# Feed-forward operand building in wider VectorE operations, and the norm's reciprocal as a power on GpSimd

### What is the reference?

```python
def rms_norm(x, g):
    xf = x.astype(jnp.float32)
    y = xf * lax.rsqrt(jnp.mean(xf * xf, axis=-1, keepdims=True) + NORM_EPS)
    return (y * g.astype(jnp.float32)).astype(x.dtype)

def swiglu(h, w_gate_up, w_down):
    gu = h @ w_gate_up
    return (jax.nn.silu(gu[..., :D_FF]) * gu[..., D_FF:]) @ w_down

for layer in range(DEPTH):
    ...
    xp = xp + yp
    xs = xs + ys
    xp = xp + swiglu(rms_norm(xp, norm_ffn[layer]), w_gate_up[layer], w_down[layer])
    xs = xs + swiglu(rms_norm(xs, norm_ffn[layer]), w_gate_up[layer], w_down[layer])
```

### What does the change do?

The operations that make differences of quarters and lows take one row tile each before. After, the buffers of quarters of adjacent row tiles are laid out at one distance from each other, and one VectorE operation covers a run of them: row tiles (0, 1) and (2, 3) in half 0, and (0, 1, 2) and (3) in half 1. Each such operation raises its semaphore by the number of its row tiles. The scaling of rows stays one operation per row tile. ScalarE's copies stay one per row tile; their wait values now name the end of the run. The order of VectorE's work changes with it. The three reciprocals of a norm become `tensor_tensor` with the power operation and an exponent of minus one on GpSimd.

```diff
+        minus_one = place("minus_one", [P, 1])
...
-        def norm_rstd(dve, s, p):
+        def norm_rstd(pool, s, p):
             b = LAST_BLOCKS[p]
             n = BLOCKS[b][1]
-            s["root"].wait(dve, p + 1)
-            dve.reciprocal(acc_sq[b][:, 0:n], root[p % 2][:, 0:n]).then_inc(s["rstd"].sem, 1)
+            s["root"].wait(pool, p + 1)
+            pool.tensor_tensor(acc_sq[b][:, 0:n], root[p % 2][:, 0:n], minus_one[:, :].to_broadcast([P, n]), ALU.pow).then_inc(s["rstd"].sem, 1)
...
-        ENDS = ((2, 3, 0, 1), (3, 2, 0, 1))
+        ENDS = ((2, 3, 0, 1), (3, 0, 1, 2))
+        RUNS = [tuple(js for js, _ in quarter_runs[h]) for h in range(2)]
...
+        def quarters_less(dve, f, h, js, out, minuend):
+
+            dst = quarter_run(h, js, out * HN, (out + 1) * HN)
+            dve.tensor_tensor(dst, quarter_run(h, js, minuend * HN, (minuend + 1) * HN), dst, ALU.subtract).then_inc(f["x_sum"].sem, len(js))
+
+        def operand_first(dve, f, h, js):
+
+            f["x_lo"].wait(dve, BEGUN[h] + js[-1] + 1)
+            f["x_sum"].wait(dve, MADE[h] + js[-1] + 1)
+            quarters_less(dve, f, h, js, 0, 1)
...
+        def operand_low(dve, f, h, phase, js):
+            last = ENDS[h].index(js[-1]) if phase == 4 else js[-1]
+            f["x_hi"].wait(dve, BEGUN[h] + 4 * phase + last + 1)
...
+            dve.tensor_tensor(operand_run(1, h, js, phase), quarter_run(h, js, lo, hi), operand_run(0, h, js, phase).bitcast(F32),
+                              ALU.subtract).then_inc(f["x_lo"].sem, len(js))
...
                 if is_first(i):
...
                     early(0)
-                    norm_rstd(dve, norm, NB - 1)
                     norm["rstd"].wait(dve, NB)
                     f["x_lo"].wait(dve, BEGUN[1])
                     operand_rows(dve, f, g, 1, 0)
                     operand_rows(dve, f, g, 1, 1)
-                    low(1, 0, 0)
                     operand_rows(dve, f, g, 1, 2)
-                    low(1, 0, 1)
                     dve.wait_ge(w_used, BEFORE[layer_of(f)] + KT)
                     operand_rows(dve, f, g, 1, 3)
-                    low(1, 0, 2)
-                    operand_first(dve, f, g, 1, 0)
-                    low(1, 0, 3)
-                    operand_first(dve, f, g, 1, 1)
...
+                    low(0, 0, 1, 2)
+                    operand_second_rows(dve, f, g, 1, 0)
+                    low(0, 3)
+                    operand_second_rows(dve, f, g, 1, 1)
+                    operand_second_rows(dve, f, g, 1, 2)
+                    operand_first(dve, f, 1, (0, 1, 2))
+                    operand_second_rows(dve, f, g, 1, 3)
+                    operand_first(dve, f, 1, (3,))
                     first_out(0)
-                    low(1, 1, 3)
...
+                    low(1, 0, 1, 2)
+                    operand_second(dve, f, 1, (0, 1, 2))
+                    low(1, 3)
+                    operand_second(dve, f, 1, (3,))
                     second_out(0)
...
-        def ffn_pool(pool, f, beside):
+        def ffn_pool(pool, f, norm, beside):
             def step(i):
+                if is_first(i):
+                    norm_rstd(pool, norm, NB - 1)
                 for c in LOW_POOL:
```

More of the change, by code:

```diff
@@ L158, in build @@
         acc_sq = [acc_all[:, c0:c0 + n] for c0, n in BLOCKS]
[L159 to L162, removed]
+        quarter_runs = [[((0, 1), at("quarter_run00", side_memory + 4128, [P, 2, 2 * HT])),
+                         ((2, 3), at("quarter_run01", stage_memory, [P, 2, 6 * HT]))],
+                        [((0, 1, 2), at("quarter_run10", side_memory + 4128, [P, 3, 2 * HT])),
+                         ((3,), at("quarter_run11", high_memory + 4096, [P, 1, 2 * HT]))]]
+        quarters = [[run[:, j - tiles[0], 0:2 * HT] for tiles, run in quarter_runs[h] for j in tiles] for h in range(2)]
         sq = [at(f"sq{j}", side_memory + 12384 + 4 * BW * j, [P, BW]) for j in range(2)]
@@ L1792, in late, with low, second_rows @@
                 late_add(dve, norm, j, order[j][0])
-            def low(phase, k):
-                operand_low(dve, f, 0, phase, k)
+            def low(phase, js):
+                operand_low(dve, f, 0, phase, js)
+            def second_rows(j):
+                operand_second_rows(dve, f, g, 0, j)
             def rows(j):
@@ L1805, in residual_dve @@
                 add(j)
-            norm_rstd(dve, norm, 0)
             norm["rstd"].wait(dve, 1)
             rest = list(range(first, TAIL - 1))
[L1809 to L1813, removed]
+            for js in RUNS[0]:
+                for j in js:
+                    operand_early(dve, f, g, j)
+                    if rest:
+                        add(rest.pop(0))
+                early_low(dve, f, js)
             add(TAIL - 1)
             sums(dve, f, "G", 0)
-            norm_rstd(dve, norm, 1)
             norm["rstd"].wait(dve, 2)
@@ L1820, in residual_dve @@
             add(TAIL)
-            low(0, 0)
+            low(0, (0, 1))
             rows(2)
-            low(0, 1)
             late(TAIL)
@@ L1826, in residual_dve @@
             rows(3)
-            low(0, 2)
-            operand_first(dve, f, g, 0, 0)
-            low(0, 3)
+            second_rows(0)
+            low(0, (2, 3))
+            second_rows(1)
+            operand_first(dve, f, 0, (0, 1))
             weight_low(0)
-            operand_first(dve, f, g, 0, 1)
-            low(1, 0)
             late(TAIL + 1)
             add(TAIL + 2)
[L1835 to L1838, removed]
+            second_rows(2)
+            second_rows(3)
+            operand_first(dve, f, 0, (2, 3))
+            low(1, (0, 1))
             weight_low(1)
@@ L1841, in residual_dve @@
             add(TAIL + 3)
[L1842 to L1845, removed]
+            operand_second(dve, f, 0, (0, 1))
+            low(1, (2, 3))
+            operand_second(dve, f, 0, (2, 3))
             weight_low(2)
[L1847 to L1850, removed]
+            low(2, (0, 1))
             late(TAIL + 3)
@@ L1853, in residual_dve @@
             weight_low(3)
-            low(2, 3)
-            low(3, 0)
-            low(3, 1)
+            low(2, (2, 3))
+            low(3, (0, 1))
             weight_low(4)
             add(TAIL + 5)
-            low(3, 2)
-            low(3, 3)
+            low(3, (2, 3))
         def residual_act(act, order, ps_free, norm, f):
@@ L1923, in residual_pool @@
             begun = [j for j in range(NB * KT) if last_use(order, j)][1] + 1
+            early = last_of_block(order, LAST_BLOCKS[0]) + 1
             if base == BASE_OUT:
@@ L1928, in residual_pool @@
                     add(j)
+                    if j == early:
+                        norm_rstd(pool, norm, 0)
             else:
@@ L1937, in residual_pool @@
                     add(j)
+                    if j == early:
+                        norm_rstd(pool, norm, 0)
+            norm_rstd(pool, norm, 1)
         SUM_ORDER = (1, 2, 5, 4)
@@ L2037, in early_high, with quarter_run, early_low @@
             act.activation(early_columns(0, j), quarters[0][j][:, HT + EARLY:2 * HT], ACT.Copy).then_inc(f["x_hi"].sem, 1)
[L2039 to L2042, removed]
+        def quarter_run(h, js, lo, hi):
+            for tiles, run in quarter_runs[h]:
+                if js[0] in tiles:
+                    return run[:, js[0] - tiles[0]:js[-1] - tiles[0] + 1, lo:hi]
+        def early_low(dve, f, js):
+            f["x_hi"].wait(dve, js[-1] + 1)
+            high, low = (X[:, 4 + js[0]:4 + js[-1] + 1, BLOCKS[2][0]:T] for X in (Xh, Xl))
+            dve.tensor_tensor(low, quarter_run(0, js, HT + EARLY, 2 * HT), high.bitcast(F32), ALU.subtract).then_inc(f["x_lo"].sem, len(js))
         def operand_rows(dve, f, g, h, j):
@@ L2047, in operand_rows, with operand_second_rows @@
             scaled(dve, f, g, h, j, quarters[h][j][:, 0:n], 0, n)
-        def operand_first(dve, f, g, h, j):
+        def operand_second_rows(dve, f, g, h, j):
             n = ready_columns(h)
             scaled(dve, f, g, h, 4 + j, quarters[h][j][:, HT:HT + n], 0, n)
-            f["x_lo"].wait(dve, BEGUN[h] + j + 1)
-            dve.tensor_tensor(quarter(h, j, 0), quarter(h, j, 1), quarter(h, j, 0), ALU.subtract).then_inc(f["x_sum"].sem, 1)
-        def operand_second(dve, f, h, j):
-            f["x_sum"].wait(dve, MADE[h] + 12)
-            f["x_lo"].wait(dve, BEGUN[h] + 4 + j + 1)
-            dve.tensor_tensor(quarter(h, j, 0), quarter(h, j, 3), quarter(h, j, 0), ALU.subtract).then_inc(f["x_sum"].sem, 1)
@@ L2062, in operand_ends @@
-        def operand_ends(dve, f, h, k):
+        def quarters_less(dve, f, h, js, out, minuend):
[5 more added lines that the diff above has]
+            quarters_less(dve, f, h, js, 0, 1)
@@ new lines, in operand_second, with operand_ends, scaled_in_run @@
+        def operand_second(dve, f, h, js):
+            f["x_sum"].wait(dve, MADE[h] + 12)
+            f["x_lo"].wait(dve, BEGUN[h] + 4 + js[-1] + 1)
```

(87 more changed lines are left out.)

### What does the profiler show before the change?

The page is one execution under the profiler, slowest core; times in us unless marked ns, Lnnn a source line. Parts: engine busy times, 40 slices in busy tenths (PEclk is TensorE's granted clock), DMA queues, the critical chain, the costliest instruction groups (busy, mean ns, idle before and its releaser), DMA issues.

```text
span 2496.7 us, 49548 instructions
## 1 busy us (share of the span) xinstructions
PE 2438.2 (98%) x18451; PEld 2243.7 (90%) x18451; DVE 1350.5 (54%) x2798; ACT 913.3 (37%) x1903; POOL 906.1 (36%) x689
## 2 busy tenths in 40 slices
PE   8999999999999999999999999999799999999999
PEld 6877776666888999999999987999799999999999
DVE  3478656776177666665403340643976666653130
ACT  5211146666234333333423351331533333333232
POOL 4234136664602222222443453425022222234443
PEclk9999999999998999999999999999999999999999
DMA  5223258775212222221634411202032222235352
GB/s 179 66 75 99 85 168 258 233 240 170 77 52 68 76 80 87 78 84 62 213 115 140 149 52 34 59 15 81 18 104 82 84 67 84 76 113 176 132 170 99
DMA packets 266612, 268.44 MB, mean 108 GB/s; under 512 B 33387, under 2 KB 175467, under 8 KB 266196
## 3 DMA queue, kind: packets, MB, share of 16 engines
q1 hardware_dynamic: 249668, 242.02, 31.7%
q10 hardware_dynamic: 16784, 24.25, 2.7%
HBM read 221.74 MB, written 44.48 MB: 107 GB/s over the span
## 4 chain that ended last, share of the span: by engine, by line
PE 69%; DVE 3%; POOL 2%; issue 1%; ACT 1%; DMA 0%; POOLq 0%; DVEq 0%; ACTq 0%
PE ps L2220 11%; PE ps L2222 11%; PE ps L2221 11%; PE ps L555 9%; PE ps L2251 7%; PE ps L2252 7%; PE ps L2253 7%; PE ps L600 1%; PE ps L602 1%; PE ps L601 1%; POOL Wl L414 1%; POOL Wh L411 1%; DVE quarters L2018 1%; POOL acc_all L503 0%; PE ps L2796 0%
## 5 line engine op out<-in xcount | busy, mean ns | idle before, releaser
L2220 PE MATMUL ps<-Xh,Rh 128*128 128x258 f32 x1408 | 401.1, 285 | 15.8 <-DVE Xl L2101 15.6
L2222 PE MATMUL ps<-Xh,Rl 128*128 128x258 f32 x1408 | 399.0, 283 | 0.0
L2221 PE MATMUL ps<-Xl,Rh 128*128 128x258 f32 x1408 | 398.3, 283 | 0.0
L2220 PEld LDWEIGHTS ps<-Xh,Rh 128*128 128x128 f32 x1408 | 267.8, 190 | 17.6 <-DVE Xl L2101 16.8
L1993 POOL TENSOR_TENSOR Rl<-raw,Rh 128x512 fp32r<-128x512 f32 x88 | 119.0, 1353 | 416.2 <-ACT Rh L1989 416.2
L2221 PEld LDWEIGHTS ps<-Xl,Rh 128*128 128x128 f32 x1408 | 267.5, 190 | 0.3
L2222 PEld LDWEIGHTS ps<-Xh,Rl 128*128 128x128 f32 x1408 | 267.1, 190 | 0.0
L1993 POOL TENSOR_TENSOR Rl<-rawu,Rh 128x512 fp32r<-128x512 f32 x80 | 108.1, 1352 | 294.2 <-ACT Rh L1989 294.2
L600 PE MATMUL ps<-Wh,Xh 128*128 128x512 f32 x512 | 202.6, 396 | 2.4 <-DVE zt L918 1.8
L602 PE MATMUL ps<-Wh,Xl 128*128 128x512 f32 x512 | 201.8, 394 | 0.0
L601 PE MATMUL ps<-Wl,Xh 128*128 128x512 f32 x512 | 201.2, 393 | 0.0
(11 more groups left out here) (378 smaller groups left out, 6993.9 us busy)
## 6 DMA issues: line engine op xcount, KB each, us to landing
raw<-in_w_gate_up SPq DMA_DIRECT2D x48, 512.0 KB, 5.3
h_dram<-xT SPq DMA_DIRECT2D x44, 516.0 KB, 3.2
rawh<-h_dram SPq DMA_DIRECT2D x88, 258.0 KB, 2.8
s<-in_w_down SPq DMA_DIRECT2D x88, 256.0 KB, 3.0
rawu<-in_w_gate_up SPq DMA_DIRECT2D x40, 512.0 KB, 5.0
kring_home<-in_cache_a_k SPq DMA_DIRECT2D x64, 256.0 KB, 3.6
ring<-in_cache_a_v SPq DMA_DIRECT2D x64, 256.0 KB, 3.6
early_raw<-in_w_down SPq DMA_DIRECT2D x44, 256.0 KB, 2.9
```

Of the source, the lines that this page charges most:

```text
L2220: nc.tensor.matmul(out, Rh[c][:, cols], xh, start=j == 0, stop=False)
L2221: nc.tensor.matmul(out, Rh[c][:, cols], xl, start=False, stop=False)
L2222: last = nc.tensor.matmul(out, Rl[c][:, cols], xh, start=False, stop=j == 3)
```

### How fast was the old version?

| | |
|---|---|
| time, median of 3 runs | 2498.61 us (2497.76 to 2498.89) |
| the profiled execution: its own time, its span | 2498.55 us, 2496.7 us |
| PE busy | 2438.2 us (98%) |
| DVE busy | 1350.5 us (54%), 2798 instructions |
| ACT busy | 913.3 us (37%) |
| POOL busy | 906.1 us (36%) |
| shares of the chain that ended last | PE 69%, DVE 3%, POOL 2%, issue 1%, ACT 1% |
| mean granted clock | 0.992 |

### What was predicted before the run?

TensorE bounds the kernel, except where half 1's first gate products wait for VectorE's lows. About 2.0 us (reciprocal) + 0.9 us (merging) per layer, twice, 5.8 us less, gave 2493 us, between 2486 and 2505 us.

### What happened to the run time?

Slower: a run takes 12.0% more time than it did.

The changed kernel takes 2796.86 us (2795.48 to 2798.07), against 2498.45 us for the kernel before on the same chip: a ratio of 1.120, 95% interval 1.118 to 1.121, or 298 us more.

The account below looks back on a forecast made before the run.

Parts of the forecast that it names:

- the price of the power: GpSimd power replacing the last reciprocal: priced like an addition, 1.01 us, centred on 1 to 3 us; about 2 us less per layer.
- worst case: GpSimd takes some 10 us per 392-column power; half 1's rows start 6 us later per layer, about 2510 us; slower: 0.23.
- some slack: Half 0, under the worst case of a 10 us power: it loses some slack as well; no size given.
- Merging: VectorE's merged operations save about 0.07 us each; half 1 loses 17, 1.2 us less some 0.3 us of waiting for copies.
- head start: Half 0 loses 20 operations, mostly hidden behind TensorE, letting VectorE reach half 1 perhaps 0.3 us sooner.
- where the time lies: Half 1, third square root to last low: time leaving VectorE's queue comes back, up to 22.6 us over both layers.

### Why was the prediction wrong?

**The main cause.** A power on GpSimd takes 0.159 us per column: 41.1, 61.5 and 62.9 us for 256, 384 and 392 columns, where VectorE's reciprocals took 1.75, 2.55 and 2.60 us. VectorE, which takes its work in order, stands still for each result (45, 62 and 61 us in layer 0), and TensorE runs out of work behind it: its waits grew by 284 us. With only the reciprocals moved and nothing else changed the kernel took 2797.7 us; with only the wide operations 2500.8 us. The changed kernel took 2796.9 us, the kernel before 2498.5 us.

**The step that failed: the price of the power.** The prediction said that no row priced a power, put it at 1 to 3 us from an addition's 1.01 us of 384 columns, and its worst case at some 10 us. The addition has the same instruction form and nearly the same width, but it does not price the function. Run by itself with all other engines idle, a power of 392 columns took 62.85 us and a multiplication of the same shape 1.00 us, 63 times less. The GPSIMD Engine Reference of the Trainium skill, in its section 3.1 on elementwise work, gives a cost per element for a `tensor_tensor` addition, about 2.6 cycles. At the 1.2 GHz with which that section counts, this makes an estimate of 0.83 us for 384 columns; the addition here took 1.01 us, of the same order. The section has no figure for the power, and the rate does not carry over to it.

**The worst case was right in form and too small.** "Half 1's rows start later by the power's length" is what happened: with only the third reciprocal as a power the kernel took 118.5 us more, 59.2 us per layer, and 62.9 us less the reciprocal's 2.6 and less 1.3 us of earlier start make 59.0 us. With 10 us the prediction came to 2510 us.

**The other two reciprocals were left out of the sum.** The prediction spoke of "some slack" in half 0. For a reciprocal of 2.6 us that holds. For powers of 41 and 61 us it does not: the first alone cost 66.9 us in all, the second alone 113.3 us. It did not ask what else stands behind the wait. VectorE waits for the power in its queue, and behind that wait stand the residual additions and the lows of the weights, which TensorE needs although they have nothing to do with the power. With the first power alone TensorE had 24 us of projections left before it waited 28.2 us in layer 0; with the second alone it waited 46.2 us there.

**Merging: wrong in sign.** The forecast was that half 1 would gain about 0.9 us per layer and half 0 give a head start of 0.3 us. The wide operations alone cost 3.5 us (ratio 1.0014, 1.0005 to 1.0024). Operations of 258 columns stand 0.34 us apart and one of 774 columns takes 0.88 us to the next, so the saving of 0.07 us for each merged operation is there. But a wide low waits for ScalarE's copies of all its row tiles. In the last phase of half 1 three copies of 0.56 us and then a low of 1.77 us stand in a row, with VectorE idle for 1.51 us, where single copies and lows had overlapped. The prediction allowed 0.3 us for this; the waits in half 1 grew from 0.28 us to 2.34 us in layer 0. The new order also put a single low of 516 columns beside a GpSimd operation, and it took 1.77 us where the same low took 0.69 us in the kernel before; that the two hinder each other was not tested. Half 0 gave no head start worth the name: the last reciprocal began 1.9 and 2.2 us after its root's start in the two layers, against 1.95 us before.

**What was right: where the time lies.** VectorE's queue between the third square root and the last low sets that stretch. With a multiplication on GpSimd in the place of the power, VectorE began its rows 1.4 us after the root instead of 4.0 us. With all operations wide this only paid for the merging (2498.4 us, ratio 1.0001); with half 1 left one row tile at a time the kernel took 2493.2 us (ratio 0.9982, 0.9973 to 0.9991). So even a cheap power would not have made the change as it stands measurably faster. The forecast time of 2493 us was reached only with a cheap operation and no merging in half 1, and that the number is the same is luck: the sum had counted a gain from merging there. No kernel that computes the same as the one before beat it.

**The rest of the 298 us.** Added waits of TensorE are 284.0 us. The other 14.4 us are longer busy time. The mean granted clock fell from 0.992 to 0.939. In layer 0 the granted clock was 1.00 from 821 to 824.3 us; TensorE then waited 64 us for half 1's lows, and from 888.5 to 891 us it was 0.50, the lower of its two levels, 1.2 of 2.4 GHz. The same matmul of 258 columns came every 0.12 us before this wait and every 0.215 us behind it. How much of the 14.4 us this makes was not taken apart: with the third power alone the busy time did not grow at all (2439.4 us against 2440.5 us).

### What carries over to other kernels?

Before an operation moves to another engine, measure that operation on that engine, by itself behind the kernel's last work if need be: one that merely fits the engine can cost sixty times its neighbour in the same instruction form. Then look at who waits for it in the program's order: on an engine that takes its work in order, a wait holds up everything behind it, and that may be what the bottleneck needs next. If the operation cannot be measured, let the range show that nothing prices it, and ask of every place it goes to, not only of the critical one, how long a delay is hidden there.

Merging operations pays only where their inputs are all there already. Behind a producer that delivers piece by piece, compare the fixed cost saved (here 0.07 us each) with the wait for the last piece (here 0.7 to 1.5 us each time).

### What did the runs show of the hardware?

- A power on GpSimd went by columns alone, 0.159 us each: 32 partitions took 62.83 us and 128 took 62.85 us, and values and exponent made no difference, not even an exponent of 2.
- In this program ScalarE's logarithm and the exponential behind it each came with a table load of 1.28 us, twice in every norm block, and the kernel was no faster for the reciprocals removed (2499.78 us against 2500.75 us).
- A VectorE low of 516 columns took 1.77 us instead of 0.69 us while a GpSimd low of 512 columns ran beside it and took 1.88 us instead of 1.53 us, in both layers of the kernel with wide operations and VectorE reciprocals. What passes between them was not tested.
